# A hybrid attention layer on eight cores: ScalarE copies a pair's outputs in half the blocks, the causal mask moves to TensorE, the opening is reordered, and three programs become one

**Profiler page.** The page is one execution under the profiler, slowest core; times in us unless marked ns, Lnnn a source line. Parts: engine busy times, 40 slices in busy tenths (PEclk is TensorE's granted clock), DMA queues, the critical chain, the costliest instruction groups (busy, mean ns, idle before and its releaser), DMA issues. The chain is left out here.

```text
span 1688.1 us, 26710 instructions; the slowest of 8 cores (1667.7 to 1688.1 us)
## 1 busy us (share of the span) xinstructions
PE 1422.0 (84%) x6984; PEld 641.6 (38%) x6984; DVE 882.6 (52%) x1297; ACT 830.0 (49%) x1186; POOL 425.4 (25%) x569
## 2 busy tenths in 40 slices
PE   3577787888777878869999984999999999999983
PEld 1133333333333333324444432444444444444431
DVE  4757665644776643124555552255555555555553
ACT  3154666778546578934444531243344334433432
POOL 2103231302232212211111111233333333333331
PEclk9677999999888999978889985999999999999996
DMA  9532121110220106059341102312232313231121
GB/s 202 98 83 54 57 54 54 54 54 20 85 55 13 41 10 108 20 98 180 86 118 39 39 26 73 118 45 81 86 103 69 115 54 103 71 113 54 54 55 64
DMA packets 44286, 122.69 MB, mean 73 GB/s; under 512 B 7263, under 2 KB 19824, under 8 KB 41072
## 3 DMA queue, kind: packets, MB, share of 16 engines
q1 hardware_dynamic: 27360, 96.89, 19.4%
q0 software_dynamic: 16784, 24.10, 8.9%
HBM read 102.98 MB, written 33.69 MB: 81 GB/s over the span
## 5 line engine op out<-in xcount | busy, mean ns | idle before, releaser
L593 ACT ACTIVATE pT<-ps 128x1024 bf16<-128x1024 f32 (+1 forms) x320 | 277.9, 892 | 160.8 <-PE ps L381 125.3
L397 PE MATMUL ps<-pT,V 128*128 128x512 bf16 (+3 forms) x640 | 186.6, 368 | 55.0 <-ACT dn L582 21.1
L381 PE MATMUL ps<-qT,kT 96*128 96x512 bf16 (+3 forms) x640 | 181.8, 366 | 41.0 <-ACT pT L593 30.7
L293 PE MATMUL ps<-hT,wreg 128*128 128x512 bf16 (+1 forms) x640 | 167.2, 401 | 21.5 <-DVE hT L645 12.4
L828 PE MATMUL ps<-hTG,wreg 128*128 128x512 bf16 x512 | 134.7, 415 | 1.2 <-DVE qt L1030 1.2
L1398 ACT ACTIVATE sa<-ps 128x512 bf16<-128x512 f32 x128 | 75.9, 593 | 121.0 <-PE ps L1217 71.4
L1217 PE MATMUL ps<-hu,wP 128*128 128x512 bf16 x512 | 122.6, 383 | 10.8 <-PEq L791 10.8
L1268 PE MATMUL ps<-wpg,x1nT 128*128 128x512 bf16 x512 | 119.1, 387 | 9.2 <-ACT x1nT L1418 9.2
L1470 DVE TENSOR_TENSOR t<-ps,sa 128x512 bf16<-128x512 f32 x128 | 85.5, 685 | 72.7 <-PE ps L1222 54.6
L1217 PE MATMUL ps<-wreg,wP 128*128 128x512 bf16 x512 | 121.0, 379 | 0.0
L381 PEld LDWEIGHTS ps<-qT,kT 96*128 96x128 bf16 x640 | 64.4, 101 | 136.6 <-issue 97.7
(11 more groups left out here) (171 smaller groups left out, 2467.5 us busy)
## 6 DMA issues: line engine op xcount, KB each, us to landing
xtP<-x SPq DMA_DIRECT2D x32, 512.0 KB, 4.9
out<-xtP SPq DMA_DIRECT2D x32, 512.0 KB, 3.0
xt<-x SPq DMA_DIRECT2D x16, 512.0 KB, 3.8
hTG<-x SPq DMA_DIRECT2D x16, 512.0 KB, 5.0
hu<-hT SPq DMA_DIRECT2D x8, 1024.0 KB, 4.9
hTG<-hu SPq DMA_DIRECT2D x8, 1024.0 KB, 9.6
hu<-hu SPq DMA_DIRECT2D x4, 2048.0 KB, 12.4
wreg<-hu SPq DMA_DIRECT2D x4, 2048.0 KB, 12.8
```

The costliest lines, as they stand in the source:

```text
L293: ins = pe.matmul(ps[o][0:width, :], lhsT=w[:, k, col:col + width], rhs=hT[:, k, :], start=k == 0, stop=k == 7)
L381: ins = pe.matmul(ps[o][:, c0:512], lhsT=kT[0:96, 2 * i + hh, T * 128:(T + 1) * 128], rhs=qT[b % 2][0:96, 2 * i + hh, c0:512], start=True, ...
L397: ins = pe.matmul(ps[4 + hh][:, c0:512], lhsT=V[:, T, i, hh:hh + 2, :].rearrange("p a d -> p (a d)"), rhs=pT[f % 3][:, hh, c0:512], start= ...
L593: act.activation(out=pT[f % 3][:, :, c0:512], in_=big[:, score_bank(f):score_bank(f) + 2, c0:512], func=AF.Exp, scale=SCALE).then_inc(*pro ...
```

**Old kernel.**

| | us |
|---|---|
| median of the runs (lowest to highest) | 1675.42 (1674.55 to 1807.38) |
| the profiled execution, its own time | 1689.62 |
| span of its slowest core, core 2 | 1688.1 |
| spans of cores 0 to 3 | 1685.1 to 1688.1 |
| spans of cores 4 to 7 | 1667.7 to 1674.0 |

**Reference program.**

```
h = rmsnorm(x);  proj = h @ w_in
# branch 1: latent attention (8 heads, 64 plain + 32 rotary columns, values of 64)
q = rmsnorm(cq) @ w_uq;  kv = rmsnorm(ckv) @ w_ukv;  rope on q_rope and k_rope
sc = (q_nope.k_nope + q_rope.k_rope) * 96**-0.5
sc = where(key position <= query position, sc, -inf)
o_mla = softmax(sc) @ v;          y_a = (o_mla * silu(gate_mla)) @ w_mla_br
# branch 2: gated linear attention in chunks, 4 heads, with a state carried along
o_gla = rmsnorm(gla(gq, gk, gv, log_a));  y_b = (o_gla * silu(gate_gla)) @ w_gla_br
merged = sigmoid(merge_a) * y_a + sigmoid(merge_b) * y_b
x = x + merged @ w_out
x = x + sigmoid(rmsnorm(x) @ w_ple_gate) * rmsnorm(p @ w_ple)
out = rmsnorm(x)
```

**Modification.** Five edits, four of them in stage M.

1. **Outputs of a pair.** In blocks 0, 1, 4 and 5 (b % 4 < 2) ACT copies each head's outputs right behind that head's logarithm, and DVE copies nothing. Blocks 2, 3, 6 and 7 stay as they were.
2. **Mask.** DVE's `mask` is gone. On diagonal tiles PE adds, behind each score matmul, a matmul of 128 columns that adds 0 where a key is allowed and -1e9 where it is not (`never`, made once at the start), so the exponential gives 0 there.
3. **Banks and shares.** `one_set` is gone: every block has two sets of score banks and two banks for the units. `SHARE` of N goes from 16 to 9.
4. **Opening.** Block 0 is prepared in the order `FIRST`: the four G units come last, behind V. The next block's input tiles are normalised beside N and G. `gin` is loaded behind the first tile of x, and `wMb` behind all other weights. The sine comes behind the second sum of squares.
5. **One program.** The stages are written into one block of five engine programs. There is no meeting between them; each engine waits at the start of a stage only for the named signals that it needs (`last`).

```diff
+        never = cst[:, 0:64].bitcast(BF16)
...
+                dve.tensor_scalar(out=never, in0=cst[:, C_TRI:C_TRI + 128], scalar1=-1.0, scalar2=1e9,
+                                  op0=ALU.add, op1=ALU.mult).then_inc(*const_ready.mark("never"))
...
+            FIRST = ([("T", t) for t in range(4)] + [("L", c) for c in range(3)] + [("K", 0), ("S", 0), ("K", 1), ("S", 1)] + [("Q", i) for i in range(4)]
+                     + [("R", 0), ("X", 0), ("X", 1)] + [("N", i) for i in range(4)] + [("V", t) for t in range(4)] + [("G", c) for c in range(4)])
...
-            SHARE = {"T": 1.0, "L": 5.0, "K": 5.0, "S": 9.0, "G": 5.0, "Q": 9.0, "R": 24.0, "X": 10.0, "N": 16.0, "V": 4.0}
+            SHARE = {"T": 1.0, "L": 5.0, "K": 5.0, "S": 9.0, "G": 5.0, "Q": 9.0, "R": 24.0, "X": 10.0, "N": 9.0, "V": 4.0}
...
                 def score_bank(f):
-                    return 0 if one_set(flat[f][0]) else 2 * (f % 2)
+                    return 2 * (f % 2)
...
-                    return (6, 2, 7, 3) if one_set(b - 1) else (6, 7)
+                    return (6, 7)
...
     scores(f), for both heads:
-                                                start=True, stop=True)
+                                            start=True, stop=j < 4 * (b % 4))
+                            if j >= 4 * (b % 4):
+                                ins = pe.matmul(ps[o][:, c0:c0 + 128], lhsT=ident[:], rhs=never, start=False, stop=True)
...
     outputs(f):
-                            pe.wait_ge(*(masked.at(f) if j >= 4 * (b % 4) else prob.at(f)))
+                        pe.wait_ge(*prob.at(f))
...
-                                    hold(4 + hh, den_ln.at(b, i, hh), o_cp.at(b, i, hh))
+                                hold(4 + hh, den_ln.at(b, i, hh), copied(b, i, hh))
...
     pair_end of ACT:
-                            act.activation(out=dn[0:64, :], in_=ps[4][64:128, :], func=AF.Ln).then_inc(*den_ln.mark(b, i, 0))
-                            act.activation(out=dn[64:128, :], in_=ps[5][0:64, :], func=AF.Ln).then_inc(*den_ln.mark(b, i, 1))
+                        for hh in range(2):
+                            own, den = slice(64 * hh, 64 * hh + 64), slice(64 - 64 * hh, 128 - 64 * hh)
+                            act.activation(out=dn[own, :], in_=ps[4 + hh][den, :], func=AF.Ln).then_inc(*den_ln.mark(b, i, hh))
+                            if b % 4 < 2:
+                                act.copy(out=oc[own, :], in_=ps[4 + hh][own, :]).then_inc(*a_cp.mark(b, i, hh))
...
     the start of stage G, on PE, and of stage P, on PE and on ACT:
+                    last(pe, "M_prob", "M_h0_in", "M_g0_in", "M_in_wG0", "M_in_wG1", "M_in_wG2")
...
+                    last(pe, "G_ub_done", "G_hu0_in", *G_WEIGHTS)
...
+                    last(act, "G_ub_done", "G_u_out0", "G_u_out1")
```

More of the change, by code:

```diff
@@ L75, in signal, with last, drain @@
         return signals[name]
-    def drain_pass(eng, name):
-        for n in sorted(signals):
-            v = 0 if known is None else known[1][name].get(n, 0)
-            if v:
-                eng.wait_ge(signals[n].sem, v)
-    def end_pass(name):
-        ends[name] = {n: s.total for n, s in signals.items()}
+    def last(eng, *names):
+        for n in names:
+            eng.wait_ge(signals[n].sem, 1 if known is None else known[1][n])
+    def drain(eng, stage):
+        last(eng, *(n for n in sorted(signals) if n.startswith(stage + "_") and signals[n].total))
     with top:
@@ L218, in pass_M @@
                 pT = [sb(st_, "pT%d" % i, [128, 2, 512], BF16) for i in range(3)]
+                sg = [sb(st_, "sg%d" % i, [128, 4, 512], BF16) for i in range(2)]
                 oc = sb(st_, "oc", [128, 512], F32)
@@ L401, in _ @@
-                        for _ in prepare(0, []):
-                            pass
-                        for b in range(8):
-                            fill = prepare(b + 1, budgets(b)) if b + 1 < 8 else iter(())
-                            for i, j in steps(b):
-                                f = at_step[b, i, j]
-                                scores(f)
-                                if f >= 2:
-                                    outputs(f - 2)
-                                next(fill, None)
@@ new lines, in prepare, with scores @@
+                    def prepare(b, bud):
+                        got, k = 0.0, 0
+                        for u in UNITS if b else FIRST:
+                            for _ in unit(b, u):
+                                got += cost(u) / size(u)
+                                while k < len(bud) and got >= bud[k] - 1e-6:
+                                    k += 1
+                                    yield
+                    def scores(f):
+                        b, i, j = flat[f]
+                        c0 = col0(b, j)
+                        T = key_tile(b, j)
+                        if i == 0 and j == 0:
+                            pe.wait_ge(*proj_cp.at(b, "Q", 3))
+                            pe.wait_ge(*q_rope.at(b))
+                        if i == 0 and j == 4 * (b % 4):
+                            pe.wait_ge(*proj_cp.at(b, "N", 3))
+                            pe.wait_ge(*k_rope.at(b))
+                        for hh in range(2):
+                            o = score_bank(f) + hh
+                            hold(o, prob.at(f))
+                            ins = pe.matmul(ps[o][:, c0:512], lhsT=kT[0:96, 2 * i + hh, T * 128:(T + 1) * 128], rhs=qT[b % 2][0:96, 2 * i + hh, c0:512],
+                                            start=True, stop=j < 4 * (b % 4))
+                            if j >= 4 * (b % 4):
+                                ins = pe.matmul(ps[o][:, c0:c0 + 128], lhsT=ident[:], rhs=never, start=False, stop=True)
+                        ins.then_inc(*score.mark(f))
@@ new lines, in tensor @@
+                    for _ in prepare(0, []):
+                        pass
+                    for b in range(8):
+                        fill = prepare(b + 1, budgets(b)) if b + 1 < 8 else iter(())
+                        for i, j in steps(b):
+                            f = at_step[b, i, j]
+                            scores(f)
+                            if f >= 2:
+                                outputs(f - 2)
+                            next(fill, None)
+                    outputs(len(flat) - 2)
```

2086 lines of the change are left out of this document (1040 added, 1046 removed).

**Effect.** The kernel now needs 2.5% less time.

The changed kernel takes 1631.8 us (median; 1630.7 to 1634.7), the kernel before 1674.6 beside it: ratio 0.975, 95% interval 0.973 to 0.977. That is 42.8 us less, where 57 were forecast (1618, range 1592 to 1648).

A forecast was written before the change was run, and what follows sets the result against it. In stage M no engine was full: preparation, with DVE busiest, paced blocks 0 and 4, and ACT bound block 7. Borders -23.4, opening -8.5 and loop -25 made -57, from 1675.4 to 1618 us, range 1592 to 1648.

The forecast's parts named there:

- loop near nothing or a border lost: Outcome case for the whole kernel: stage M's loop gains almost nothing or one border's gain fails, 1632 to 1650 us, chance 0.27.
- Borders, -23.4: Between stages M and G and G and P: PE's idle gaps go, -12.4, -1.5 and -9.5 us, together -23.4.
- Opening, -8.5: Before the first scores: they start at about 78 instead of 86.72 us, -8.5, bounds -4 and -11.4.
- the loop gives nothing: Rival in stage M: PE's 26 us of mask matmuls eat DVE's relief, 1643 or 1649 us; its case has chance 0.27.
- Masks: Stage M's diagonal tiles: 256 mask matmuls cost PE 26 us, 13 if loads hide; DVE loses 6.0 us a block.
- these cancel: Six blocks outside 0 and 4: PE's 18.9 us of copy and mask waits offset 19 us of mask matmuls.
- Copies: Blocks 0, 1, 4, 5: DVE loses 5.5 us each, ACT gains 4.8; a pair's end delays the next exponential 1.2.
- Relief of DVE in blocks 0 and 4, -10 and -9: Blocks 0 and 4, paced by preparation with DVE busiest, shrink by 10 and 9 us; bounds 0 and 20 each.
- collapse: Rival: preparation gains DVE's full relief, 20 us each in blocks 0 and 4, 5 in 1 and 5; 1591 us, chance 0.2.
- halved banks: Rival in blocks 0 and 4: two unit banks instead of four make PE wait, 22 us a block; 1688 us, chance 0.04.
- falling clock: Rival in blocks 0 and 4: fewer banks make PE pause more, its clock falling to 0.6; 1657 us, chance 0.04.
- Clock, -3: Blocks 0 and 4: fewer PE pauses turn some matmuls warm; half of 6 us is taken, -3.

**Why the prediction was right in part and wrong in part.**

The time is within the range and on the side forecast, but 14 us above the forecast and at the edge between its own sum (1605 to 1632) and the case "loop near nothing or a border lost". The borders and the opening went nearly as worked out. That the loop's total, 17 us for 25, came near is luck: it is the sum of one term that was put at 0 outside four blocks and gave 22, one that was put at 0 and gave 6, and one that was to be part of the gain and cost 11. By its own steps:

- **Borders, -23.4.** Measured by the one-program kernel: -20.9. The two idle times went as forecast (-12.5 and -9.4, forecast -12.4 and -9.5), and the matmuls at the lower clock level in P were fewer too, 8 for 11, against "it stays cold there either way". What the step didn't have is that block 7, ahead of the border, grows by 3.6 us at a lower clock. In the changed kernel it is 2.
- **Opening, -8.5.** The first scores came at 78.9, forecast 78, and the reason was as worked out, G as the last thing in front of them, though only in part at the upper clock level (0.76). In time the opening is worth 5.0 to 6.6 us; that some of it would come back in the blocks wasn't in the step. (With the lower bound of 4 us here, the rival "the loop gives nothing" comes to 1648, not 1649.)
- **Masks.** The price, 26 us on PE with a lower bound of 13, came to 4 to 6. The row that it was taken from the earlier trace rows has 256 loads busy for 18.6 us, 73 ns each; 112 ns is the mean of one record, and the records overlap. That the sum would come out 2 us lower at a lower price has no working behind it: 26 less 21 is 5. The larger miss is that most of a mask matmul lies beside a wait of PE. The gain was put into blocks 0 and 4, where PE had most idle time, and cancelled elsewhere. It is 22 us and lies in nearly all blocks: 5 to 7 us in each of blocks 1 and 5, about 2 to 3 in blocks 0, 2, 3, 6 and 7, none in block 4 on the core compared. The step "these cancel" is the one that failed: it set PE's waits for masks and copies against PE's full mask time, and left out PE's waits for the rest of DVE's work, which fell by 20 us.
- **Copies.** The prediction counted them as part of the relief in blocks 0, 4, 1 and 5 and charged ACT 4.8 us in a block that has time to spare. They cost 11.3 us. ACT isn't full in those blocks (53 of 77 us), but at a pair's end it is in the chain: logarithm, copy, logarithm, copy, and PE and the next exponentials behind them. The step named the delay (1.2 us for each pair's end) and then let it cancel.
- **Relief of DVE in blocks 0 and 4, -10 and -9.** DVE was relieved by what was said, to 46 and 39 us, and the blocks went from 76.2 to 75.2 and from 64.2 to 67.5. The step that read DVE's 49.7 of 63 us busy as the bound failed. With the mask alone moved, block 4 lasts 64.2 us on three cores, as with the old loop, and 60.6 to 61.3 on the other five. In block 4 of the changed kernel PE waits 3.6 us for q's transfers, 3.1 for ACT's copies, 2.7 and 2.4 for DVE: a chain through several engines (by its own test, "if blocks 0 and 4 don't shrink", the step is wrong), which the prediction had named against its "collapse" rival, and which spoke as much against its own -9.
- **`SHARE` of N, 0.** It is worth some 6 us, in blocks 2 and 6 above all; by what way wasn't looked into. **Banks, a risk:** nothing either way. The rivals of the halved banks and of the falling clock in their form didn't come. In blocks 1 and 5 the clock is lower on some cores with the copies on ACT than with the copies on DVE.
- **Clock, -3.** The sum that it comes from is loose: a clock that rises by 0.06 from about 0.8 is 7% of 99 us, so 7 and not "a tenth" and not 6. Block 0 rose from 0.72 to 0.84 and block 4 fell from 0.84 to 0.80 (core 6); no net gain is to be seen. The Trainium skill (TensorE: Matmul & The Clock Gate, A second HAM failure mode: psum-queue depth-cycling) says that frequent short idles between groups of matmuls, as PE cycles through PSUM banks, make the clock drop and recover. Core 6 agrees for the idles, at 0.89 in blocks 1 and 5 with the longer pauses for ACT's copies and at 0.98 and 0.95 with the shorter; cores 5 and 7 have 0.95 in block 5 with the longer ones too. Whether two or four banks are in rotation made no difference to the time (1631.8 and 1631.3).

By experiment, from the kernel before to the changed one in steps of one edit: one program -20.9, opening -5.0, mask -21.8, share -6.3, banks 0, copies +11.3, in all -42.7. These are differences along one chain, so that they add up to the measured 42.8 tests nothing; a part measured elsewhere in the chain can differ, as the opening does (6.6 on the changed kernel).

**What to carry to other kernels.**

An engine that is 70% busy on average can still be the bound at one moment: before work is moved onto it, look at what waits there at that moment, and whether two engines were doing it side by side. PE's small extra matmuls cost a fraction of their busy time where PE waits between steps anyway, so here 256 of them paid in place of 128 operations of DVE that stood in front of work for which PE waited. Count what such an operation holds up behind it, and not only the waits for its own result: those were 8.8 us of the 29 that went. Try each part of a combined change alone: here one part took back 11 of the 28 us that the others of the loop gave.

**What the hardware showed that was not expected.**

The same instructions run at two clocks. In one execution of the kernel with the copies on DVE, block 7 lasts 65.3 us on core 3 and 68.9 on core 1. Here are 653 to 670 us, within it, on core 3 and then on core 1 (columns as above):

```profile
653.00:670.00 17.00, 14.87 (x75) 6.50 (x73) 1.38 (x2) 16.17 (x20) 2.99 (x3) 1.00 0.03 9
```

```profile
653.00:670.00 17.00, 15.13 (x70) 6.43 (x68) 1.38 (x2) 15.12 (x19) 2.99 (x3) 0.90 0.03 9
```

Core 3 gets through 75 matmuls and core 1 through 70. What decides between the two was not found.

A 128x128 load with 128 columns behind a score matmul keeps the loader busy for 104 ns and costs some 20 ns of this kernel's time (3.6 and 6.1 us for 256), with one per score and with two.

A copy of 64x512 from PSUM by ACT takes 0.579 us, less than DVE's 0.69, and yet the kernel is 11.3 us slower with 32 of them on ACT.
